# Decoder step on 8 cores: first halves of three cache pages among the queries' small matmuls, three weight splits in halves, the keys' norm later

### What does this kernel compute?

```python
def decompress(latent, lw):
    kv = (latent @ lw['w_kvb']).reshape(*latent.shape[:-1], H_A, NOPE_DIM + V_DIM)
    return rmsnorm(kv[..., :NOPE_DIM], lw['g_kn']), kv[..., NOPE_DIM:]

# mla_prompt: scores of 64 own rows against 512 keys
s = (jnp.einsum('bqhd,bkhd->bhqk', qn, k_nope) + jnp.einsum('bqhr,bkr->bhqk', qr, k_rope)) * scale
# mla_sample: lat is the 16 cached pages and the new rows
k_nope, v = decompress(lat, lw)
s = (jnp.einsum('qhd,khd->hqk', qn, k_nope) + jnp.einsum('qhr,kr->hqk', qr, kr)) * scale
# layer_tail
h = h + mixed @ lw['w_o']
f = rmsnorm(h, lw['g_ffn'])
h = h + (jax.nn.silu(f @ lw['w_gate']) * (f @ lw['w_up'])) @ lw['w_down']
h = h + gate * (p_l @ lw['w_ple_proj'])
```

### Which lines change?

`pa0` now runs between `qA1` and the window heads' third product, `pa1` after `sw1`, `pa2` after `qa`. For that, `pt0` is split into its parts earlier (ScalarE ahead of `kn2`'s copy, VectorE ahead of the keys' square sums), `qx` goes ahead of `kn3`, and the root and the scaling of the keys' norm go behind `turned(3)` and behind `nw`. In the page loop `pt1`, `wo2` and `wo3` are copied and subtracted in halves of 1,024 columns at the steps in `HI_STEPS` and `LO_STEPS`; `diagonal(1)` goes from step 5 to 4 and `less_greatest(1)` from step 8 to 7, each ahead of a subtraction.

```diff
 ROT = 6
+AHEAD = 3
+LATER = ("pt1", "wo2", "wo3")
+HI_STEPS = (3, 4, 6, 7, 9, 11)
+LO_STEPS = (4, 5, 7, 8, 10, 11)
 UNITS = [f"ks{t}" for t in range(5)] + [f"lk{t}" for t in range(5)] + [f"vs{t}" for t in range(5)] + ["cq0", "cq1", "qs"]
 UNITS += ["cqT", "lT0", "lT1", "lTn", "kTn", "kT0", "kT1", "qb0", "qb1", "kT2", "kT3", "qsT", "ex1", "va0", "va1", "S0", "va2", "va3", "S1", "T0"]
-UNITS += ["kn0", "kn1", "T1", "ex0", "ex2", "S2", "kn2", "kn3", "qx", "T2", "S3", "qA0", "qA1", "sw0", "sw1"]
-UNITS += ["qa", "rp0", "rp1", "rp2", "rp3", "nw", "T3"]
+UNITS += ["kn0", "kn1", "T1", "ex0", "ex2", "S2", "kn2", "qx", "kn3", "T2", "S3", "qA0", "qA1", "pa0", "sw0", "sw1"]
+UNITS += ["pa1", "qa", "pa2", "rp0", "rp1", "rp2", "rp3", "nw", "T3"]
...
 for i in range(NPG):
-    UNITS += [f"pa{i}", f"pb{i}"] + PAGE_STEPS.get(i, [])
+    UNITS += ([f"pa{i}"] if i >= AHEAD else []) + [f"pb{i}"] + PAGE_STEPS.get(i, [])
 UNITS += ["pan", "pbn", "S6", "S7", "sB", "woB0", "mT0", "mB0", "oAl", "T6", "den0", "T7", "oAT", "sA", "wo0", "wo1", "fT0", "g0", "fT1", "u0"]
...
     UNITS += [f"g{n}", f"u{n}", f"hT{n - 1}"]
         xt01 = at("xt01", [P, 2, D], o_kS)
...
         hidLo = at("hidLo", [P, DFF // P, RQ], o_kS, F32R)
-        knSq = at("knSq", [P, NT, W], o_kS)
+        knSq = at("knSq", [P, NT, W], o_x + 2048 * 4)
         OnB = at("OnB", [P, W], o_kS + 3 * W * 4)
...
         sq = at("sq", [P, 5, W], o_sq)
                     wait_used(act, hi_after[name])
...
+            def hi_first(name):
+                wait_piece(act, name)
+                wait_used(act, hi_after[name])
+                act.activation(high(name, 0, PIECE // 2), raw(name, 0, PIECE // 2), ACT.Copy)
+            def hi_second(name):
+                next(weights)
+                act.activation(high(name, PIECE // 2, PIECE // 2), raw(name, PIECE // 2, PIECE // 2), ACT.Copy).then_inc(w_hi, 1)
             weights = iter(WEIGHTS[1:])
...
             def next_hi():
             latent_keys((0, 1))
...
             exp(2)
-            latent_keys((2, 3))
+            next_hi()
+            latent_keys((2,))
             wait_full(act, "qx")
             act.activation(qX[:, :, :], B("qx")[:, 0:9 * HQ].rearrange("p (c n) -> p c n", c=9), ACT.Copy).then_inc(free[bank("qx")], 1)
+            latent_keys((3,))
             turned(2)
-            exp(3)
-            act.wait_ge(sums, summed("kn"))
-            rms_root("kn", nkn[:, :], nkn[:, :], NOPE)
             for i in range(2):
...
                                ACT.Copy).then_inc(free[bank(f"qA{i}")], 1)
-            next_hi()
+            def first_half(i):
+                rows = NEW if i == NPG else slice(0, P)
+                a = "pan" if i == NPG else f"pa{i}"
+                if i >= 3:
+                    act.wait_ge(pg_sum, i - 2)
+                wait_full(act, a)
+                act.activation(sqPage[rows, i % 3, 0:272], B(a)[rows, 0:272], ACT.Square).then_inc(free[bank(a)], 1)
+            first_half(0)
+            exp(3)
             for i, n in enumerate((512, NW * P - 512)):
...
                 act.activation(SW[:, i * 512:i * 512 + n], B(f"sw{i}")[:, 0:n], ACT.Copy).then_inc(free[bank(f"sw{i}")], 1)
+            first_half(1)
             wait_full(act, "qa")
             act.activation(wkHi[:, :, 512:], B("qa")[:, 0:KC * HQ].rearrange("p (c n) -> p c n", c=KC), ACT.Copy).then_inc(qa_hi, 1)
+            first_half(2)
             act.wait_ge(set_, 5)
...
             turned(3)
+            act.wait_ge(sums, summed("kn"))
+            rms_root("kn", nkn[:, :], nkn[:, :], NOPE)
...
                 rows = NEW if i == NPG else slice(0, P)
-                a, b = ("pan", "pbn") if i == NPG else (f"pa{i}", f"pb{i}")
-                if i >= 3:
-                    act.wait_ge(pg_sum, i - 2)
-                wait_full(act, a)
-                act.activation(sqPage[rows, i % 3, 0:272], B(a)[rows, 0:272], ACT.Square).then_inc(free[bank(a)], 1)
+                b = "pbn" if i == NPG else f"pb{i}"
+                if i >= AHEAD:
+                    first_half(i)
                 wait_full(act, b)
...
                 act.activation(SA[rows, i, :], B(b)[rows, 240:272], ACT.Copy).then_inc(free[bank(b)], 1)
                 for hd in [int(u[2:]) for u in PAGE_STEPS.get(i, []) if u[:2] == "KT"]:
...
                     act.activation(KTA[0:QK, hd, :], B(f"KT{hd}")[0:QK, :], ACT.Copy).then_inc(free[bank(f"KT{hd}")], 1)
-                if i in (4, 7, 9):
-                    next_hi()
+                if i in HI_STEPS:
+                    (hi_first, hi_second)[HI_STEPS.index(i) % 2](LATER[HI_STEPS.index(i) // 2])
                 if i == 6:
...
                 if i == 8:
             end("ex0", mm(heads(begin("ex0")[0:HQ, :], NOPE), rep, qS[0:RQ, :, 0:NOPE], start=True, stop=True))
...
             scores(2)
-            decompress("kn", (2, 3))
+            decompress("kn", (2,))
             values(1)
...
                 wait_evacuated(pe, f"ex{z}")
                 for c in range(HP):
...
             end("qx", turn(b[:, 8 * HQ:9 * HQ], QR4[:, :, :].rearrange("p a r -> p (a r)")))
+            decompress("kn", (3,))
             turned(2)
...
             for i in range(2):
                 for hd in range(HP):
...
                 end(f"qA{i}", ins)
+            def page_half(i, z):
+                unit = "ab"[z]
+                unit = f"p{unit}n" if i == NPG else f"p{unit}{i}"
+                rows = slice(0, RQ if i == NPG else P)
+                name = f"pt{i // 8}"
+                dst = begin(unit)[rows, 0:272]
+                w = slice(z * 272, (z + 1) * 272)
+                for c in range(KC):
+                    if i == NPG:
+                        hi, lo = lTnHi[:, c, :], lTnLo[:, c, :]
+                    else:
+                        k = (i % 8) * 256 + c * P
+                        hi, lo = high(name, k, P), low(name, k, P)
+                    mm(dst, hi, wkHi[:, c, w], start=(c == 0), stop=False)
+                    mm(dst, hi, wkLo[:, c, w], start=False, stop=False)
+                    ins = mm(dst, lo, wkHi[:, c, w], start=False, stop=(c == KC - 1))
+                end(unit, ins)
+            pe.wait_ge(wk_lo, 1)
+            wait_weights("pt0")
+            page_half(0, 0)
             values(2)
...
             wait_evacuated(pe, "qx")
                     if i == 1 and c == 1:
...
                 end(f"sw{i}", ins)
+            page_half(1, 0)
...
             wkt = ring[:, slot("wkt"), 0:HP * KVL].rearrange("p (a n) -> p a n", a=HP)
                 for a in range(HP):
...
             end("qa", ins)
+            page_half(2, 0)
...
             for j in range(4):
             turned(3)
...
             def page(i):
-
-                a, b = ("pan", "pbn") if i == NPG else (f"pa{i}", f"pb{i}")
...
+                    page_half(i, 0)
+                page_half(i, 1)
...
                 b = begin(f"KT{hd}")
                     ins = mm(b[0:RQ, 0:1], OnB[:, c * RQ:(c + 1) * RQ], ones[:, 0:1], start=(c == 0), stop=(c == HP - 1))
...
-            pe.wait_ge(wk_lo, 1)
             wait_evacuated(pe, "qa")
             for i in range(NPG):
-                if i % 8 == 0:
-                    wait_weights(f"pt{i // 8}")
+                if i == 8:
+                    wait_weights("pt1")
                 page(i)
...
                     values(3)
                     v.tensor_tensor(low(name, 0, n), raw(name, 0, n), high(name, 0, n).bitcast(F32),
...
+            def lo_half(name, z):
+                c0 = z * PIECE // 2
+                if z == 0:
+                    v.wait_ge(w_hi, WEIGHTS.index(name) + 1)
+                ins = v.tensor_tensor(low(name, c0, PIECE // 2), raw(name, c0, PIECE // 2), high(name, c0, PIECE // 2).bitcast(F32), ALU.subtract)
+                if z == 1:
+                    next(weights)
+                    ins.then_inc(w_lo, 1)
             def recip_of(name, x):
...
                 v.reciprocal(x, x).then_inc(recip, 1)
             v.tensor_copy(QR4[:, :, :], QR1[:, :].unsqueeze(1).broadcast_to([HQ, 4, ROPE])).then_inc(qb_m, 1)
...
             probs(2)
+            next_lo()
+            masked(3)
...
             square_sums("kn", nkn[:, :], knSq[:, :, :].rearrange("p t (h d) -> p (t h) d", d=NOPE))
-            masked(3)
             probs(3)
-            recip_of("kn", nkn[:, :])
-            for t in range(NT):
-                v.tensor_tensor(kA[:, t, :, 0:NOPE], kA[:, t, :, 0:NOPE], spread(nkn[:, t * H:(t + 1) * H], NOPE), ALU.mult).then_inc(kn_n, 1)
-            next_lo()
             v.wait_ge(qa_hi, 1)
...
                             ALU.subtract).then_inc(free[bank("qa")], 1)
                 last = v.tensor_tensor(ST[NEW, t, :].rearrange("p (h q) -> p h q", q=NQ), new[:, z],
...
             last.then_inc(free[bank("nw")], 1)
+            recip_of("kn", nkn[:, :])
+            for t in range(NT):
```

(12 more changed lines are left out.)

### Where does the old version spend its time?

The page is one execution under the profiler, slowest core; times in us unless marked ns, Lnnn a source line. Parts: engine busy times, 40 slices in busy tenths (PEclk is TensorE's granted clock), DMA queues, the critical chain, the costliest instruction groups (busy, mean ns, idle before and its releaser), DMA issues.

```text
span 332.0 us, 4484 instructions; the slowest of 8 cores (329.4 to 332.0 us)
## 1 busy us (share of the span) xinstructions
PE 304.3 (92%) x1766; PEld 216.8 (65%) x1766; DVE 219.1 (66%) x252; ACT 210.4 (63%) x304; POOL 43.2 (13%) x54
## 2 busy tenths in 40 slices
PE   0899999999999999789879988899999999999992
PEld 0688899888888344589666846555556668555550
DVE  0660349961568725723676769687998897996774
ACT  2656589432786664736874575869587667984471
POOL 0000140000013345313354301000000000000000
PEclk9999999999999999959999999999999999999998
DMA  6999995899898999999966776799999999999101
GB/s 155 327 319 288 288 318 210 177 147 246 221 320 239 155 172 271 226 251 269 296 220 233 256 244 231 224 351 317 322 354 320 339 341 337 346 335 342 67 0 34
DMA packets 14805, 83.88 MB, mean 253 GB/s; under 512 B 2487, under 2 KB 2500, under 8 KB 7232
## 3 DMA queue, kind: packets, MB, share of 16 engines
q1 hardware_dynamic: 12528, 78.14, 77.2%
q0 software_dynamic: 1968, 5.16, 6.1%
q10 hardware_dynamic: 288, 0.28, 0.7%
HBM read 82.95 MB, written 9.01 MB: 277 GB/s over the span
## 4 chain that ended last, share of the span: by engine, by line
PE 65%; DVE 12%; ACT 7%; DMA 7%; SPq 5%; issue 4%; DVEq 0%; ACTq 0%
PE ps L803 16%; PE ps L805 15%; PE ps L804 15%; DMA ring<-in_wst 7%; PE ps L934 4%; PE ps L793 3%; DVE ringLo L1334 3%; PE ps L1035 2%; PE ps L1037 2%; PE ps L1036 2%; ACT ringHi L486 2%; ACT moreHi L486 1%; SPq L415 1%; SPq L412 1%; PE ps L902 1%
## 5 line engine op out<-in xcount | busy, mean ns | idle before, releaser
L1334 DVE TENSOR_TENSOR ringLo<-ring,ringHi 128x2048 fp32r<-128x2048 f32 (+2 forms) x27 | 58.2, 2158 | 23.5 <-ACT ringHi L486 23.5
L803 PE MATMUL ps<-ringHi,xHi 128*128 128x512 f32 (+2 forms) x144 | 52.8, 367 | 10.8 <-DVE ringLo L1363 9.7
L486 ACT ACTIVATE ringHi<-ring 128x2048 fp32r<-128x2048 f32 (+2 forms) x27 | 48.7, 1808 | 15.3 <-PE ps L805 10.2
L804 PE MATMUL ps<-ringHi,xLo 128*128 128x512 f32 (+2 forms) x144 | 52.4, 364 | 0.0
L805 PE MATMUL ps<-ringLo,xHi 128*128 128x512 f32 (+2 forms) x144 | 52.2, 363 | 0.0
L803 PEld LDWEIGHTS ps<-ringHi,xHi 128*128 128x128 f32 x144 | 27.7, 192 | 15.3 <-DVE ringLo L1363 9.7
L805 PEld LDWEIGHTS ps<-ringLo,xHi 128*128 128x128 f32 x144 | 27.7, 192 | 4.0
L804 PEld LDWEIGHTS ps<-ringHi,xLo 128*128 128x128 f32 x144 | 27.7, 192 | 3.9
L1334 DVE TENSOR_TENSOR ringLo<-ring,moreHi 128x2048 fp32r<-128x2048 f32 x12 | 27.4, 2286 | 3.3 <-ACT moreHi L486 3.3
L805 PE MATMUL ps<-ringLo,fHi 128*68 128x512 f32 (+1 forms) x68 | 25.9, 380 | 0.0
L1334 DVE TENSOR_TENSOR moreLo<-more,ringHi 128x2048 fp32r<-128x2048 f32 x10 | 22.6, 2286 | 4.1 <-ACT ringHi L486 4.1
(11 more groups left out here) (324 smaller groups left out, 612.9 us busy)
## 6 DMA issues: line engine op xcount, KB each, us to landing
ring<-in_wst SPq DMA_DIRECT2D x34, 1024.0 KB, 9.7
more<-in_wst SPq DMA_DIRECT2D x14, 1024.0 KB, 9.0
out_o_ck<-in_ck SPq DMA_DIRECT2D x4, 1022.0 KB, 18.4
out_o_cv<-in_cv SPq DMA_DIRECT2D x4, 1022.0 KB, 20.8
ring<-in_wst SPq DMA_DIRECT2D x5, 768.0 KB, 7.0
xt<-in_xtok SPq DMA_DIRECT2D x4, 512.0 KB, 20.4
xRaw<-in_xT SPq DMA_DIRECT2D x3, 640.0 KB, 13.2
ring<-in_wst SPq DMA_DIRECT2D x2, 896.0 KB, 7.2
```

What stands on the lines that cost most here:

```text
L486: act.activation(high(name, 0, n), raw(name, 0, n), ACT.Copy).then_inc(w_hi, 1)
L803: mm(out, hi, wpart(name, 0, c0, n), start=first, stop=False)
L804: mm(out, lo, wpart(name, 0, c0, n), start=False, stop=False)
L1334: v.tensor_tensor(low(name, 0, n), raw(name, 0, n), high(name, 0, n).bitcast(F32), ALU.subtract).then_inc(w_lo, 1)
```

### How long did it take before?

| | before |
| --- | --- |
| time, median of 3 | 334.27 us |
| the profiled execution | 333.77 us, span of its slowest core 332.0 us |
| spans of the eight cores | 329.4 to 332.0 us |
| TensorE busy, VectorE busy, ScalarE busy | 92%, 66%, 63% of the span |
| granted TensorE clock, mean of each core | 0.982 to 0.988 |
| DMA | 83.88 MB, mean 253 GB/s |
| page loop on TensorE (slowest core) | from 142.7 us to about 191 us |
| gathers of cache pages, 100 to 160 us, issue to landing | least 6.0, median 7.7, most 9.7 us |
| first half of page 1, six matmuls | starts 148.15, second half starts 148.99 |
| second half of page 1 | starts 148.99, next work starts 149.75 |
| six matmuls of page 0's second half | start 144.22, next work starts 145.71 |
| page 0's first six (clock at its lower level) | start 142.71, second half starts 144.22 |

### What was expected?

TensorE was taken to bound the kernel where the change acts. The terms summed as +2.4 - 1.5 + 1.5 - 3.0 = -0.6 us, giving 333.7 us, range 331.2 to 336.0.

### What happened to the run time?

The kernel now needs 1.5% more time.

The changed kernel takes 338.97 us (median of 4, 338.31 to 339.71) against 334.20 for the kernel before in the same rounds: ratio 1.0146, 95% interval 1.0121 to 1.0170. That is 4.8 us slower where 0.6 us faster was forecast, and outside the range of 331.2 to 336.0. The profiled execution took 338.31 us; the spans of its cores are 330.2 to 336.5 us (329.4 to 332.0 before). On the chip of the first four experiments one die ran at a lower clock in every execution, those of the kernel before included (345.26 us), so of these four only the cores 4 to 7, on the other die, are read, and their median times are only a hint.

What follows compares the result with a forecast made beforehand.

Steps and rivals of the forecast that it cites:

- what is given back: Ahead of the page loop: ScalarE's stand for pt0, about 2 us, and the later keys' norm, first KT 2.4 us later.
- the strongest way to the other side: Late gather and clock dip wholly on the pages behind the new gap: 3 us more lost than counted, 336 us.
- The wait for the norm: Ahead of the first KT: norm starts after T3, ends about 149.2 us; new TensorE gap 3 to 4 us, KT 2.4 later.
- The gathers: ScalarE at pt0's split stands from about 128.3 to 130.7 us for the last gather; all behind about 2 us later.
- The clock: TensorE's clock probably still dips, now behind the new gap, costing up to 1.5 us more than before.
- Two halves already done: First halves put into TensorE's first gaps, 0.77 us each; two already done count 1.5 us against the losses.
- Both later waits go: Page loop: TensorE's waits for m (1.3 us) and ST (1.7 us) both go, 3.0 us saved.
- The FFN passes it on: Behind the page loop the FFN keeps TensorE full and should pass the change in time on unchanged.

Runs made afterwards that it cites:

- the first four experiments: Changed kernel with pt0's gathers earlier (350.57 us), keys' norm at its old place (343.20), both (343.78); kernel before with only the page loop's part (342.77).

### Why was the prediction wrong?

The change was forecast at 0.6 us faster and is 4.8 us slower. The mechanisms that were named are in the trace, but two terms of what is given back were too small. The first KT (the first turned block of the prompt keys, where the page loop begins to need the normed keys) was put 2.4 us later and came 5.5 us later, because the wait for the gathers of pt0 and the delay behind it were under-sized. The fall of the clock was put at 1.5 us and cost 2.6. The prediction had named this as the strongest way to the other side, a late gather and a dip that falls wholly on the pages, and priced it at 3 us more than counted; it was 5.4 us more.

**The main cause** of the measured loss is the new place of the keys' norm. With the root and the scaling alone back where they were, the kernel took 332.51 us against 332.74 for the kernel before on the same chip (ratio 0.9982, interval 0.9958 to 1.0006); with them moved the ratio is 1.0146. About 5.5 us come back, more than the whole loss. In the traced execution with the norm put back ScalarE also stood 1.3 us less for the gathers (mean of eight cores), which the norm, standing behind that copy in its program, does not explain. But the stretch from the rotary scores of the pages (`rp`) to the scores `S4` lies behind that wait, and there the norm alone was moved: it takes 21.5 us in the changed kernel and 14.9 with the norm put back (mean of eight cores). In the new place the norm can begin only when the copy of the turned probabilities T3 is done, and table load 1.28, root 0.32, reciprocal 0.35 and scaling 2.50 us have nothing to hide behind; TensorE stands 3.87 us on every core of the changed kernel, and the rest of the 6.6 us is mostly the clock behind it. The Trainium skill puts a table load at about 1,283 ns (page "ScalarE: Activation LUTs", section "What ACT_TABLE_LOAD costs"), and the trace agrees with 1.28 us.

**The wait for the norm: right in kind and length, the date wrong.** The prediction gave a gap of 3 to 4 us and a first KT 2.4 us later than before. The gap is 3.87 us, but the first KT starts 5.5 us later (mean of the eight cores, 150.6 against 145.2), because all ahead of it was late too.

**The gathers: under-sized, from rows of other gathers.** The prediction took ScalarE to wait for pt0 until about 130.7 us, which is the last issue, 122.97, plus 7.7, and all behind it to come 2 us later. ScalarE stood 0.7 to 4.4 us, over 3.4 us on six of eight cores, and the window's first product started 4.7 us later than before (mean of eight), of which 0.8 us is the first half `pa0` itself. The 6.0 to 9.7 us that were taken for pt0 are not of pt0: on that core (7) the trace of the kernel before has no landing of a pt0 gather, and the figure is that of five gathers of the later `pl` pages, issued from 146.6 to 158.4 us. The views of the two tiles there and of pt0's own gathers on core 4 (100 to 124 us), all of the kernel before:

```profile
L437 POOL DMA_INDIRECT ring<-in_pgl,pidx x5: 944/944/947, 146.6 to 158.4; - x5
DMA to landing us min/median/max: 6.0/7.7/9.7
...
DMA to landing us min/median/max: 10.1/13.6/14.9
```

On core 4 pt0's last gather took 10.6 us, on core 6 5.9, and ScalarE, which came to pt0 only at 134.6 to 137.0 us, never waited for them. In the changed kernel the last one took 8.8 to 9.6 us on three cores (4, 5 and 7) and ended the stall. What held them was other traffic: with three 1 MB copies of the cache moved out of the way, the last one took 2.7 to 2.8 us, ScalarE did not stand at all, and the window's first product came 4.2 us earlier on the four cores compared. With the gathers only issued 8 us earlier ScalarE still stood up to 3.6 us. The Trainium skill says that DMAs of all issuing engines run on the same 16 DMA engines and interleave (page "DMA: Bandwidth & Descriptors", section "Issuing engines are not separate DMA queues"). The trace agrees: the gathers are issued by GpSimd and the copies by SyncE, and still the one held the other, 8.8 to 9.6 against 2.7 to 2.8 us. How much of the 4.8 us this stall is by itself is not shown, since the kernel without it also moved the copies' traffic behind the loop and lost 2.3 us there. No kernel took away both losses at once.

**The clock: under-sized.** Up to 1.5 us was allowed for a dip. With the norm in its old place and the clock at full speed, the first KT to S4 takes 11.27 us on every core; in the changed kernel it takes 12.6 to 16.7, on average 2.8 us more. The kernel before needed 13.0 us with two first halves more in it (1.5 us), so its clock cost it only 0.2 us there. On five cores the changed kernel's clock fell twice, once behind the gap around 134 to 136 us and once at the wait for the norm; on the other three once, at that wait, and for 10.2 to 13.7 us.

**Two halves already done, 1.5 us: right.** The 0.77 us for each fit: 11.27 + 1.54 = 12.8 us, which is what the fastest cores of the kernel before took for that stretch.

**Both later waits go, 3.0 us: right but for the rest.** Both are gone; a new wait of 0.8 us for the probabilities of S4 came, and the stretch from S4 to the window's values is 2.5 us shorter (14.35 instead of 16.85, eight cores). The page loop's part alone on the kernel before shortened it by 2.3 us on four cores, as the changed kernel did on the same four.

**The FFN passes it on: right.** From the window's values to the end it took 155.4 us before and 155.3 after.

Put together with the measured sizes, for the mean of eight cores: +5.5 for the first KT, -1.5 for the halves, +2.6 for the clock, -2.5 in the loop, -0.2 behind it: +3.9 us, which is the mean span's 330.5 to 334.4. The slowest core went from 332.0 to 336.5 us. That the metric is the slowest core adds to it: the gathers land at different times on each core, and the spans now differ by 6.3 us, where they differed by 2.6. It also shows in the kernel with the norm put back: over its ten executions the mean core ended at 326.9 us, 3.1 us ahead of the kernel before on that chip, but its cores differ by 6.6 us (2.4 before), and its median time is only level. So what is left of the change without the moved norm is a gain for the mean core that the slowest one hardly sees.

### What carries over to other kernels?

Before work of one engine is put later, ask what the bottleneck engine wants from it next: here 4.5 us of table load, root, reciprocal and scaling were hidden under small matmuls, and moved behind the last of them they stood alone on the path. When a load's consumer is put earlier, do not take its old landing time for granted; check that the landing times at hand are those of this load, look at what else is in flight on the DMA, and read the worst core, not the mean. A gap of the matrix engine costs more than its length when the clock falls behind it: read the same stretch at full clock from another kernel to see how much.

### What did the hardware show that was not expected?

On core 7 gathers issued up to 8 us earlier landed no earlier (the last at 131.3 us instead of 131.9, median from issue to landing 17.1 us instead of 13.6), while taking 3 MB of DRAM-to-DRAM copies out of their way brought the median to 2.7 us. The half clock outlasted the gap by far: around and behind a wait of 3.87 us the clock stood at 1.2 GHz for 3.4 to 13.7 us, mostly with TensorE busy, and how long differed from core to core in the same execution.
